# Order of the steps within an expert chunk: one fixed matmul step moved behind the first variable step, and a phase's row products moved ahead of the second copy round

### What is the reference?

```python
def moe_swiglu(x, w_router, w1, w3, w2):
    # top-2 of 8 experts; FFN_EXPERT = 3584
    ...
    def expert_block(args):
        xb, e = args
        h = jax.nn.silu(xb @ w1[e]) * (xb @ w3[e])
        return h @ w2[e]
    y = lax.map(expert_block, (x_blocks, block_expert)).reshape(rows, D)
    y = y * gate_pad[:, None].astype(y.dtype)
    out = jnp.zeros((n_tok + 1, D), y.dtype).at[tok_pad].add(y)[:n_tok]
    return out.reshape(B, T, D)
```

### What was edited?

At PE, three fixed steps of a chunk now come first, then the fourth fixed step directly ahead of the second variable step, so the first variable step stands ahead of it; the signal that the chunk's fixed steps are done moves with the fourth. At DVE and ACT, the products (or sums) of row groups 1 and 2 of the phase that has ended come ahead of the second copy round and no longer ahead of the third. In the `flips_first` chunk all three groups come ahead of the wait for the chunk, and ACT's store of the flipped rows ahead of its second copy round.

```diff
@@ PE @@
-                        for kk in range(CK):
+
+                        def fixed(kk):
                             for g in range(2):
                                 ins = rows_by(g, kk, lambda b: w4[:, b, :, kk])
-                        ins.then_inc(sem("rows_done" if last else "fixed_done"), 1)
+                            return ins
+
+                        for kk in range(CK - 1):
+                            fixed(kk)
                         for kk in range(CK):
+                            if kk == 1:
+                                fixed(CK - 1).then_inc(sem("rows_done" if last else "fixed_done"), 1)
                             u = CK * c + kk
                             pe.wait_ge(sem("copied_dve"), u + 1)
                             pe.wait_ge(sem("copied_act"), u + 1)
@@ ACT @@
                         if ended:
-                            silu(ph - 1, 0)
+                            for b in range(NB if flips_first(c) else 1):
+                                silu(ph - 1, b)
                         act.wait_ge(sem(f"moe_w{c % 2}"), 32 * (c // 2 + 1))
                         for kk in range(CK):
                             u = CK * c + kk
-                            if kk == 2 and ended:
-                                silu(ph - 1, 1)
-                                silu(ph - 1, 2)
+                            if kk == 1 and ended:
                                 if flips_first(c):
                                     store_flip(up_index(ph - 1))
+                                else:
+                                    silu(ph - 1, 1)
+                                    silu(ph - 1, 2)
@@ DVE @@
                         if ended:
-                            take_rows(ph - 1, 0)
+                            for b in range(NB if flips_first(c) else 1):
+                                take_rows(ph - 1, b)
                         dve.wait_ge(sem(f"moe_w{c % 2}"), 32 * (c // 2 + 1))
                         for kk in range(CK):
                             u = CK * c + kk
-                            if kk == 2 and ended:
+                            if kk == 1 and ended and not flips_first(c):
                                 take_rows(ph - 1, 1)
                                 take_rows(ph - 1, 2)
```

### What did one profiled run look like?

One profiled execution on the slowest core, in us unless ns is written; L12 is line 12 of the kernel. 1 busy time (PEld: TensorE's weight loads), 2 busy tenths in 40 slices (PEclk: granted clock), 3 DMA queues, 4 the chain that ended last, 5 costly groups with the idle time before them and its releaser, 6 DMA issues.

```text
span 3209.6 us, 67924 instructions
## 1 busy us (share of the span) xinstructions
PE 2898.3 (90%) x26308; PEld 1889.0 (59%) x26308; DVE 1566.6 (49%) x5142; ACT 1042.7 (32%) x2748; POOL 0.2 (0%) x4
## 2 busy tenths in 40 slices
PE   8979999977888888888888887988999999899998
PEld 7748887856455555555555555444444444556887
DVE  5551004564467676767676773774322210354331
ACT  3121002221455545555545542253211100243210
POOL 0000000000000000000000000000000000000000
PEclk9979999997999999999999998999999999999999
DMA  5543443473599999999999981100122212211441
GB/s 202 210 196 122 154 141 109 142 279 105 166 323 324 326 328 321 320 319 323 326 321 325 323 298 70 66 27 27 53 79 79 79 67 78 79 53 53 147 153 67
DMA packets 205858, 576.06 MB, mean 179 GB/s; under 512 B 6496, under 2 KB 6624, under 8 KB 179040
## 3 DMA queue, kind: packets, MB, share of 16 engines
q1 hardware_dynamic: 205536, 571.72, 51.7%
HBM read 570.65 MB, written 1.05 MB: 178 GB/s over the span
## 4 chain that ended last, share of the span: by engine, by line
PE 60%; DMA 22%; DVE 12%; issue 2%; ACT 2%; DVEq 1%; SPq 1%; ACTq 0%
PE P L491 44%; DMA ring<-ws_moe 20%; PE P L888 4%; DVE arena L1826 4%; DVE ring L1826 2%; DMA ring<-ws_b 2%; PE P L667 1%; PE P L574 1%; PE P L584 1%; DVE small L1478 1%; DVEq L1823 1%; PE P L593 1%; PE P L652 1%; PE P L856 1%; PE P L542 1%
## 5 line engine op out<-in xcount | busy, mean ns | idle before, releaser
L491 PE MATMUL P<-arena,ring 128*128 128x256 f32 (+1 forms) x2784 | 902.9, 486 | 22.7 <-ACT arena L1123 22.7
L491 PEld LDWEIGHTS P<-arena,ring 128*128 128x128 f32 x2784 | 534.2, 192 | 381.5 <-issue 336.1
L888 PE MATMUL P<-arena 128*32 128x256 f32 x6496 | 369.3, 380 | 5.5 <-DVE Y L1804 2.6
L888 PE MATMUL P<-ring,arena 128*32 128x256 f32 x4256 | 281.3, 415 | 90.0 <-DMA ring<-ws_moe 77.9
L491 PE MATMUL P<-X_sb,ring 128*128 128x256 f32 x1504 | 335.2, 385 | 3.9 <-ACT X_sb L1102 3.9
L491 PEld LDWEIGHTS P<-X_sb,ring 128*128 128x128 f32 x1504 | 289.6, 194 | 45.2 <-issue 5.3
L1826 DVE COPY arena<-ring 128x256 f32 x1120 | 234.9, 292 | 157.1 <-DMA ring<-ws_moe 142.5
L888 PEld LDWEIGHTS P<-arena 128*32 128x32 f32 x6496 | 214.3, 110 | 142.9 <-DVE ring L1826 8.0
L888 PEld LDWEIGHTS P<-ring,arena 128*32 128x32 f32 x4256 | 148.0, 119 | 209.1 <-DMA ring<-ws_moe 90.9
L1826 DVE COPY arena<-arena 128x256 f32 x1120 | 234.2, 292 | 66.9 <-DMA arena<-ws_moe 49.0
L1323 ACT ACTIVATE arena<-ring 128x256 f32 x560 | 181.9, 403 | 231.7 <-DMA ring<-ws_moe 170.4
(11 more groups left out here) (360 smaller groups left out, 2598.7 us busy)
## 6 DMA issues: line engine op xcount, KB each, us to landing
ring<-ws_moe SPq DMA_DIRECT2D x84, 2048.0 KB, 13.1
arena<-ws_moe SPq DMA_DIRECT2D x84, 2048.0 KB, 13.9
ring<-ws_b SPq DMA_DIRECT2D x137, 1024.0 KB, 4.8
ring<-ws_a SPq DMA_DIRECT2D x67, 1024.0 KB, 5.0
cst_sb<-cst SPq DMA_DIRECT2D x1, 1664.0 KB, 8.5
X_sb<-xT SPq DMA_DIRECT2D x1, 1024.0 KB, 4.9
X_sb<-ctxT SPq DMA_DIRECT2D x1, 1024.0 KB, 4.7
out<-Y SPq DMA_DIRECT2D x2, 512.0 KB, 2.6
```

Source lines behind the costliest of these rows:

```text
L491: ins = nc.tensor.matmul(bank(i, n), blockap(s, b % SLOT), rhs(kk), start=kk == 0, stop=kk == k - 1)
L888: ins = nc.tensor.matmul(acc(g // 2)[BR * j:BR * (j + 1), g % 2], x[:, b * BR:(b + 1) * BR], weights_of(b), start=k == 0, stop=last and kk ...
```

### How fast was the old version?

| what | value |
|---|---|
| median of 3 runs | 3209.21 us |
| the profiled execution's own time | 3211.39 us |
| its span in the trace | 3209.6 us |
| PE matmul busy | 2898.3 us (90%) |
| DVE busy | 1566.6 us (49%) |
| ACT busy | 1042.7 us (32%) |
| expert weights, loads of 2 MB | 84 into ring, 84 into arena |

### What was expected?

Bound: the loop of load, DVE's copies and PE's first variable step, with loads not saturated. 3209.2 - 6 (ordinary waits) - 6 (first down chunk of the last part) = 3197 us, range 3184 to 3208.

### Faster or slower?

About level: a run takes 0.49% less time than it did.

The changed kernel took 3196.29 us, the median of 6 runs (3192.72 to 3200.37), against 3211.31 us for the kernel before in as many runs: a ratio of 0.9951 with a 95% interval of 0.9937 to 0.9966; that is 15.0 us between the medians and 15.7 by the ratio.

A forecast was written before the change was run, and what follows sets the result against it.

The forecast's parts named there:

- The loop named as the bound: Expert stage, two alternating 4 MB buffers: load, DVE's copies and PE's first variable step, which must end before the fourth copy round.
- the fixed step that was moved: At PE, one fixed step (1.34 us after idling) leaves the first variable step's way; about 6 us reaches the end.
- an order and not a sum: Chunks where DVE alone sets the hold: moving the products by one round changes the order, not the sum.
- The sum: The forecast total: 3209.2 - 6 - 6 = 3197 us, for ordinary waits and the first down chunk of the last part.
- The 32.5 us: Idle time ahead of DVE's copies not released by the load, 14.6 and 17.9 us; about half expected to go.
- the one special chunk: First down chunk of the last part: DVE's last copies wait 7.36 us for PE; most goes, counted as 6 us.
- The other side that was feared: PE idles longer, starts more chunks at low clock; half of 84 lose 0.3 us: about 3216 us; chance of slower 0.08.

### Why was the prediction right in its time, and which of its steps were not?

The forecast was 3197 us; the kernel took 3196.29, and in a second comparison 3199.86. That the first came within 1 us is partly luck: the forecast was a gain of 12 us on 3209.2, and the two measurements gave 15.7 and 10.3 us by their ratios, on 3211.31 and 3208.70.

The main cause is that loads which used to be issued late, because DVE's last copies of a chunk waited for PE, are issued earlier, so that the load queue is dry for less time. It is seen best in one single chunk, the first down chunk of the last part. There the two issues of loads around the late copies lay 21.51 and 21.38 us apart in two traces of the kernel before and lie 15.86 and 16.74 us apart in two of the changed kernel, about 5 us less, and the queue's full stop, with 0 GB/s from 1888 to 1892 us, is gone. With only this chunk's products and flip moved the kernel took 3203.73 us against 3208.61 (0.9984, interval 0.9970 to 0.9998), 5.1 us by the ratio. With everything but these the kernel took 3203.41 us (0.9987, interval 0.9976 to 0.9998), 4.2 us, and about 1 us of that is still this chunk, as PE's new order shortens its interval of issues to 20.35 us. Together that is 9.3 us, and the whole, run again, was 10.3 us faster; but each part's interval begins at 0.6 us, so how the gain divides is known only roughly.

For the other chunks the cause is less directly shown. Their copies waited 29.4 and 28.3 us for PE in two traces of the kernel before and 11.5 and 8.9 us in two of the changed one. But the queue's mean rate from 842 to 1860 us hardly moved, 324 and 323 GB/s before against 325 and 324 after, so that the shorter dry time there is argued from the waits and the timed runs, and not seen by itself.

- The loop named as the bound (load, copies, first variable step, fourth copy round, next load) is what the traces show. All 82 issues of expert weights from 840 to 1920 us waited for DVE's copies last, and those copies waited 36.8 us for PE before and 14.2 after. The Trainium skill (Perfetto Trace Analysis, Identifying Performance Opportunities) tells one to look for gaps on the engine that should be saturated and then for the semaphore that ends them; here the clearest gap was the queue's, a DMA share of 0.00 from 1888 to 1892 us, and what ended it was the issue behind DVE's last copies, at 1892.98 us. The trace agrees.
- The prediction gave this gain to the fixed step that was moved, and said of the products that they would change an order and not a sum. That step is not borne out as it was put. The products alone do bring nothing measurable (1.0002, interval 0.9987 to 1.0017), but PE's order alone does not either (0.9994, interval 0.9980 to 1.0007): without the earlier products PE's waits for its banks rise from 29.3 to 79.6 us. In the waits of the copies the two parts alone save 5.3 and 6.5 us, which is hardly more than two traces of unchanged code differ by, together 17.2. That both are needed for the time as well is likely, but the intervals of the three runs overlap, so it stays open.
- The sum had a double count. The 32.5 us of copies that waited for something other than the load held the 7.36 us of the one special chunk, which the prediction counted again by itself. What was left for the ordinary chunks was 25.1 us; the forecast halved the whole 32.5 and let 6 us of it reach the end. Measured were 4.2 us, about 1 us of it in the special chunk.
- The special chunk was put at 6 us, from 7.36 us of waiting that was to go nearly all. Alone it brought 5.1 us by the ratio and 3.8 us between its two issues, and 4.16 us of the wait stayed; 2.71 stayed with PE's new order too, where the two issues came 4.6 to 5.7 us closer together. So "nearly all" was too much, and the 6 us was near the gain of both parts in that chunk. Two things hold it up: PE's first fixed steps run mostly at the low clock, after PE had been idle (granted clock 0.57 of full speed in the 4 us from 1872 in the changed kernel), and PE does not start when the load has landed, but some 2.5 us later, at 1871.23 us, when ACT has stored the flipped rows behind its first copy round (copies from 1868.74 us, the store from 1870.29 for 0.85 us). That the matmuls wait for this store is read from the code and the order of the two; no run took it away.
- The other side that was feared, more chunks that start at the low clock and a slower kernel, did not come. In the stretch from 842 to 1860 us the mean granted clock is 0.96 in both kernels. A little of it is there: PE took 59.0 ns per matmul instruction in that stretch against 58.4 before (898.25 us for 15214 and 882.18 us for 15105), and the kernel was faster all the same. PE did idle while it waited for loads, and some chunks started at the low level before and after alike: four fixed steps took 5.35 us before in one such chunk, three took 4.92 after in another. The Trainium skill (TensorE: Matmul & The Clock Gate, Part 1: The HAM clock gate) gives the two levels as 1.2 and 2.4 GHz, the lower one as the state after idling; the trace agrees, with a granted clock of 0.50 from 1406 to 1408 us of the kernel before, after PE had been idle for 2.64 us.
- The first measurement, 15.0 us between the medians, is more than the mechanism gives. In that pair of traces the expert stage is 11.2 us shorter, and the other 4.0 us come from code ahead of it and behind it that is the same. What made them is not settled; in the traces of the second comparison 2.1 of the 9.2 us between the spans lie outside the stage.

### What carries over to other kernels?

When several engines share a double buffer, ask of each buffer which instruction releases it last, and what that instruction waited for; a wait there, at the copies that release a buffer here, can hold up the next load, while 29.3 us of waits at PE, busy for 86% of the stage, were removed without a measurable gain, as its next wait was for the load. Look for the one odd chunk, too: the chunk with a single wait of 7.36 us was worth about as much as all the others with their 29 us of small waits (5.1 us, and 4.2 us or less, with wide intervals). When two reorderings meet at the same step, as a matmul that comes earlier and the sums that free its banks, time them apart and together before crediting either.

### What did the runs show that was not expected?

- Removing all waits of PE's expert matmuls for products and sums (29.3 us, at an engine that is busy for 914.69 of the 1058 us from 842 on), by moving only the ordinary chunks' products, moved the time by a factor of 1.0002 (0.9987 to 1.0017): PE waited longer for the loads instead (122.6 us, where it was 106.4).
- The load queue, when it has work, moves more than its mean: stretches of 2 us reached 389 to 407 GB/s, where the stage's mean is 320. The mean is set by the dry stretches and by slower stretches as at 1420 us (258 GB/s at a DMA share of 1.00), whose cause was not looked into.
- One kernel's stage differs by 3 to 4 us from trace to trace: 1068.65 and 1073.02 us for the whole change, and 3.1 to 3.6 us in a stretch of unchanged code. Parts worth 4 to 5 us had to be told by twelve timed runs each, and by the waits that they remove, rather than by one trace.
